# Gate products of 64 or 32 rows issued in pairs, with packed weights and a half-swapped copy

## The diff under test

The weights of a gate tile are packed as two full blocks (one for each of the two gates) and one block (gate tiles 0 and 2) or two blocks (gate tile 1) that hold the parts with 64 or 32 rows, loaded by three DMAs a unit instead of one. The products of 64 or 32 rows are issued alternately for the two gates, on different rows of the array: `a` runs over the three matmuls, `which` over the two gates. For 64 rows, the second gate needs conv tile 1 with its halves swapped; four DMAs in each group copy it, of the high and of the low part, ahead of two of the weight loads on their queue. The copies lie over two tiles of `C`, so the seed of conv tile 4 waits for gate tile 2, and the second group's copy for the fourth decay step. Both lists of stages and the four lists of steps are in a new order.

```diff
 STAGES0 = [
...
-    ('xr', 4, 0), ('xr', 4, 1), ('G', 2), ('mv', 1), ('xr', 5, 0), ('T', 0, 0), ('T', 0, 1), ('xr', 5, 1), ('T', 0, 2), ('T', 0, 3), ('PV', 0, 0), ('PV', 0, 1),
-    ('G', 3), ('PV', 0, 2), ('gate', 0), ('PV', 0, 3), ('G', 4), ('gate', 1), ('gate', 2), ('G', 5), ('gate', 3), ('gate', 4), ('gate', 5),
+    ('xr', 4, 0), ('G', 2), ('xr', 4, 1), ('T', 0, 0), ('mv', 1), ('T', 0, 1), ('xr', 5, 0), ('xr', 5, 1), ('T', 0, 2), ('PV', 0, 0), ('T', 0, 3), ('PV', 0, 1),
+    ('G', 3), ('gate', 0), ('PV', 0, 2), ('PV', 0, 3), ('G', 4), ('gate', 1), ('gate', 2), ('G', 5), ('gate', 3), ('gate', 4), ('gate', 5),
 ]
...
 def columns_of(unit):
 
-    return 2 * len(GATE_K[unit[1] % 3]) * P if unit[0] == "G" else 1024
+    if unit[0] == "G":
+
+        return (4 if unit[1] % 3 == 1 else 3) * P
+    return 1024
...
+SWAP_BEFORE = [("xr", 4), ("gate", 2)]
...
+        swap = [over("C", "swap0", [P, 2, S], f32r, 4 * 4 * S), over("C", "swap1", [P, 2, S], f32r)]
...
+            def load_gates(u):
+
+                j = UNITS[u][1] % 3
+                loaded, n = slot_loaded[SLOT[u]], len(GATE_K[j])
+                dst, src = slot(u).rearrange("p (b c) -> p b c", c=P), wst[u].rearrange("p (b c) -> p b c", c=P)
+                full = 0 if j == 0 else 1
+                sync.dma_start(dst[:, 0:2, :], src[:, full:2 * n:n, :]).then_inc(loaded, 16)
+                if j == 1:
+                    sync.dma_start(dst[32:P, 2:4, :], src[32:P, 0:2 * n:n, :]).then_inc(loaded, 16)
+                    sync.dma_start(dst[0:32, 2:4, :], src[0:32, 2:2 * n:n, :]).then_inc(loaded, 16)
+                else:
+                    half0, half1 = (slice(0, 64), slice(64, P)) if j == 0 else (slice(64, P), slice(0, 64))
+                    sync.dma_start(dst[half0, 2, :], src[half0, 1 - full, :]).then_inc(loaded, 16)
+                    sync.dma_start(dst[half1, 2, :], src[half0, n + 1 - full, :]).then_inc(loaded, 16)
+
+            def swap_halves(i):
+
+                sync.wait_ge(conv_split, 2 * (3 * i + 1) + 2)
+                if i:
+                    sync.wait_ge(lru_gated, 4)
+                    sync.wait_ge(bank_done, DONE["G", 2, 1, 1] + 1)
+                for n, (to, of) in enumerate(((slice(64, P), slice(0, 64)), (slice(0, 64), slice(64, P)))):
+                    for part, src in enumerate((conv_high[1], conv_low[1])):
+                        sync.dma_start(as32(swap[i][to, part, :]), as32(src[of, :])).then_inc(swapped[n], 16)
...
             def gates(j):
-                u, ks = UNIT["G", j], GATE_K[j % 3]
+
+                u, ks, i = UNIT["G", j], GATE_K[j % 3], j // 3
                 unit_here(u)
+                hi, lo, full = high(u), low(u), j % 3
                 for h in range(2):
-                    pe.wait_ge(conv_split, 2 * (j - j % 3 + ks[-1]) + h + 1)
                     hs = slice(h * HALF, h * HALF + HALF)
-                    for which in range(2):
-                        g = ("G", j, h, which)
-                        bank_free(g)
-                        for i, k in enumerate(ks):
-                            n = which * len(ks) + i
-                            ns = slice(n * P, n * P + P)
-                            last = passes(bank_of(g)[:, :], high(u)[:, ns], low(u)[:, ns], conv_high[k][:, hs], conv_low[k][:, hs],
-                                          i == 0, i == len(ks) - 1)
-                        last.then_inc(bank_done, 1)
+                    pe.wait_ge(conv_split, 2 * (3 * i + ks[-1]) + h + 1)
+                    out = [bank_of(("G", j, h, which))[:, :] for which in range(2)]
+
+                    def whole(first, last):
+
+                        for which in range(2):
+                            ns = slice(which * P, which * P + P)
+                            if first:
+                                bank_free(("G", j, h, which))
+                            passes(out[which], hi[:, ns], lo[:, ns], conv_high[full][:, hs], conv_low[full][:, hs], first, last)
+
+                    def partial(pieces, blocks, first, last):
+
+                        for which in range(2):
+                            if first:
+                                bank_free(("G", j, h, which))
+                        for a in range(3):
+                            for which in range(2):
+                                (rows, xh, xl), ns = pieces[which], slice(blocks[which] * P, blocks[which] * P + P)
+                                ins = T.matmul(out[which], (lo if a == 2 else hi)[rows, ns], (xl if a == 1 else xh)[rows, hs],
+                                               start=first and a == 0, stop=last and a == 2)
+                                if a == 2:
+                                    ins.then_inc(bank_done if last else rows_done, 1)
+
+                    if full == 1:
+
+                        top, tail = (slice(0, 32), conv_high[2], conv_low[2]), (slice(96, P), conv_high[0], conv_low[0])
+                        partial((top, tail), (2, 3), True, False)
+                        whole(False, False)
+                        rows_met[0] += 2
+                        pe.wait_ge(rows_done, rows_met[0])
+                        partial((tail, top), (2, 3), False, True)
+                    else:
+
+                        whole(True, False)
+                        pe.wait_ge(swapped[full // 2], 32 * (i + 1))
+                        here, there = (slice(0, 64), slice(64, P)) if full == 0 else (slice(64, P), slice(0, 64))
+                        partial(((here, conv_high[1], conv_low[1]), (there, swap[i][:, 0, :], swap[i][:, 1, :])), (2, 2), False, True)
...
+                if j == 4:
+
+                    act.wait_ge(*used(UNIT["G", 2]))
                 was_read(("xr", j, 1))
                 A.activation(C[:, j, :], XR[:, 3:3 + S], ACT.Identity, scale=col[:, 3, j:j + 1], bias=col[:, 4, j:j + 1]).then_inc(conv_seeded, 1)
```

More of the change, by code:

```diff
@@ L72 @@
 STAGES1 = [
[4 rows of a table removed]
[3 rows of a table added]
+    ('BT', 5), ('wot', 0, 1), ('wot', 0, 2), ('BV', 4), ('BV', 5), ('wot', 1, 1), ('wot', 0, 3), ('wot', 1, 2), ('wot', 1, 3), ('XN', 0),
 ]
@@ L111 @@
 VECTOR_STEPS0 = [
-    ('split', ('xr', 1)), ('ns', 0), ('squares',), ('scale', 0, 0), ('scale', 0, 1), ('msum',), ('mk', 0, 0), ('split', ('qm', 0, 0)), ('mk', 0, 1), ('taps', 0),
-    ('scale', 1, 0), ('toep',), ('split', ('qm', 0, 1)), ('scale', 1, 1), ('taps', 1), ('mk', 1, 0), ('scale', 2, 0), ('split', ('xr', 2)), ('split', ('G', 0)),
-    ('cut', 0), ('qm', 0, 0), ('cut', 1), ('scale', 2, 1), ('split', ('xr', 3)), ('constants',), ('qm', 0, 1), ('taps', 2), ('S', 0, 0), ('S', 0, 1), ('cut', 2),
@@ L115 @@
-    ('decay', 0), ('scale', 3, 0), ('split', ('G', 1)), ('scan', 0), ('S', 0, 2), ('S', 0, 3), ('mk', 1, 1), ('scale', 3, 1), ('split', ('xr', 4)), ('split', ('G', 2)),
-    ('taps', 3), ('decay', 1), ('scale', 4, 0), ('scale', 4, 1), ('scan', 1), ('cut', 3), ('split', ('xr', 5)), ('taps', 4), ('decay', 2), ('cut', 4), ('scale', 5, 0),
-    ('scan', 2), ('split', ('G', 3)), ('scale', 5, 1), ('split', ('gate', 0)), ('PV', 0, 0), ('taps', 5), ('split', ('gate', 1)), ('split', ('G', 4)), ('PV', 0, 1),
@@ L118 @@
[L118 to L121, removed]
+    ('split', ('xr', 1)), ('ns', 0), ('squares',), ('scale', 0, 0), ('scale', 0, 1), ('taps', 0), ('msum',), ('mk', 0, 0), ('mk', 0, 1), ('split', ('qm', 0, 0)),
@@ new lines @@
+    ('split', ('qm', 0, 1)), ('scale', 1, 0), ('scale', 1, 1), ('taps', 1), ('cut', 0), ('mk', 1, 0), ('toep',), ('split', ('xr', 2)), ('split', ('G', 0)), ('cut', 1),
+    ('qm', 0, 0), ('constants',), ('scale', 2, 0), ('qm', 0, 1), ('scale', 2, 1), ('split', ('xr', 3)), ('taps', 2), ('split', ('G', 1)), ('S', 0, 0), ('S', 0, 1),
+    ('cut', 2), ('decay', 0), ('S', 0, 2), ('mk', 1, 1), ('scale', 3, 0), ('S', 0, 3), ('scan', 0), ('scale', 3, 1), ('split', ('xr', 4)), ('taps', 3),
+    ('split', ('G', 2)), ('decay', 1), ('scan', 1), ('scale', 4, 0), ('scale', 4, 1), ('taps', 4), ('split', ('xr', 5)), ('cut', 3), ('decay', 2), ('cut', 4),
@@ new lines @@
+    ('scale', 5, 0), ('scan', 2), ('split', ('G', 3)), ('scale', 5, 1), ('PV', 0, 0), ('taps', 5), ('split', ('gate', 0)), ('split', ('gate', 1)), ('split', ('G', 4)),
+    ('PV', 0, 1), ('cut', 5), ('PV', 0, 2), ('PV', 0, 3), ('decay', 3), ('split', ('gate', 2)), ('scan', 3), ('y', 0), ('gate', 0), ('split', ('G', 5)), ('gate', 1),
+    ('decay', 4), ('split', ('gate', 3)), ('gate', 2), ('scan', 4), ('split', ('gate', 4)), ('gate', 3), ('decay', 5, 0), ('split', ('gate', 5)), ('gelu', 0),
+    ('split', ('wout', 0, 0)), ('times', 0), ('gate', 4), ('split', ('wout', 0, 1)), ('gate', 5), ('decay', 5, 1), ('y', 1), ('gelu', 1), ('scan', 5, 0), ('scan', 5, 1),
@@ L122 @@
+    ('times', 1), ('y', 2), ('y', 3), ('y', 4), ('split', ('wout', 0, 2)),
 ]
 SCALAR_STEPS0 = [
-    ('split', ('xr', 1)), ('squares',), ('ns', 0), ('nsb',), ('split', ('qm', 0, 0)), ('softplus',), ('seed', 0), ('msum',), ('split', ('qm', 0, 1)),
```

(46 more changed lines are left out.)

## The program it belongs to

```python
def _rglru_branch(xr, conv_w, conv_b, gx_w, gx_b, ga_w, ga_b, lam):
    xc = causal_conv(xr, conv_w) + conv_b               # (1, 1024, 768)
    xb = xc.reshape(B, S, 8, 96)                        # 8 blocks of 96 channels
    gate_x = sigmoid(einsum('bsnh,nhk->bsnk', xb, gx_w) + gx_b)
    gate_a = sigmoid(einsum('bsnh,nhk->bsnk', xb, ga_w) + ga_b)
    log_a = -8.0 * gate_a * softplus(-lam)
    a = exp(log_a)
    b = sqrt(-expm1(2.0 * log_a)) * gate_x * xc
    return scan(h = a * h + b)                          # over the sequence
```

## Where the time went without the edit

| | before |
|---|---|
| median of 3 runs | 533.12 us (532.51 to 552.29) |
| the profiled execution | 531.36 us |
| its span in the trace, slowest core | 529.6 us |
| spans of the eight cores | 526.3 to 529.6 us |
| granted TensorE clock, by core | 0.983 to 0.990 |
| TensorE busy | 483.9 us (91%) |
| VectorE busy | 421.9 us (80%) |
| ScalarE busy | 366.1 us (69%) |
| share of the chain that ended last | TensorE 78%, VectorE 10%, ScalarE 4%, DMA 4% |

### One profiled run, no edit

The page is one execution under the profiler, slowest core; times in us unless marked ns, Lnnn a source line. Parts: engine busy times, 40 slices in busy tenths (PEclk is TensorE's granted clock), DMA queues, the critical chain, the costliest instruction groups (busy, mean ns, idle before and its releaser), DMA issues.

```text
span 529.6 us, 7550 instructions; the slowest of 8 cores (526.3 to 529.6 us)
## 1 busy us (share of the span) xinstructions
PE 483.9 (91%) x2758; PEld 422.9 (80%) x2758; DVE 421.9 (80%) x636; ACT 366.1 (69%) x567; POOL 2.7 (1%) x12
## 2 busy tenths in 40 slices
PE   0899999999999858899999999999978879999994
PEld 0677878788888758799999999999955658888883
DVE  1787288976988998999999867686876589899983
ACT  4774048576888865776666655654789798999782
POOL 0000000000000001000000000000000000000000
PEclk9999999999999897899999999999999999999998
DMA  8932264032664294569777777777993469999941
GB/s 190 331 128 79 92 153 121 4 116 79 199 214 123 85 327 168 178 188 286 232 239 232 228 237 231 223 235 229 274 323 130 156 219 310 330 334 340 317 174 40
DMA packets 39937, 107.17 MB, mean 202 GB/s; under 512 B 3900, under 2 KB 16604, under 8 KB 39900
## 3 DMA queue, kind: packets, MB, share of 16 engines
q1 hardware_dynamic: 37408, 104.79, 62.5%
q10 hardware_dynamic: 2492, 1.90, 2.0%
HBM read 103.99 MB, written 1.11 MB: 198 GB/s over the span
## 4 chain that ended last, share of the span: by engine, by line
PE 78%; DVE 10%; ACT 4%; DMA 4%; issue 2%; SPq 1%; DVEq 0%; ACTq 0%
PE bank L678 21%; PE bank L598 14%; PE bank L600 14%; PE bank L599 13%; PE bank L679 9%; DMA Xp<-xT 3%; DVE ringl L1362 2%; DVE morel L1362 1%; PE bank L661 1%; PE bank L706 1%; ACT wh L1034 1%; PE bank L852 1%; DMA ring<-wst 1%; DVE CS L1362 1%; PE bank L790 1%
## 5 line engine op out<-in xcount | busy, mean ns | idle before, releaser
L1362 DVE TENSOR_TENSOR ringl<-ring,wh 128x1024 fp32r<-128x1024 f32 (+2 forms) x53 | 62.0, 1178 | 14.3 <-ACT wh L1034 13.5
L1034 ACT ACTIVATE wh<-ring 128x1024 fp32r<-128x1024 f32 (+2 forms) x53 | 53.8, 1021 | 27.4 <-DMA ring<-wst 20.4
L598 PE MATMUL bank<-HL,wh 128*128 128x512 f32 (+1 forms) x112 | 44.3, 396 | 15.6 <-DVE ringl L1362 13.5
L1362 DVE TENSOR_TENSOR morel<-more,wh 128x1024 fp32r<-128x1024 f32 (+1 forms) x45 | 53.4, 1208 | 4.1 <-ACT wh L1034 3.2
L678 PE MATMUL bank<-HLw,wh 128*128 128x384 f32 x176 | 52.5, 369 | 2.0 <-DVE CS L1362 2.0
L1034 ACT ACTIVATE wh<-more 128x1024 fp32r<-128x1024 f32 (+1 forms) x45 | 46.3, 1044 | 9.2 <-PE bank L679 6.1
L678 PE MATMUL bank<-hid,wh 128*128 128x384 f32 x176 | 50.5, 359 | 0.0
L599 PE MATMUL bank<-HL,wh 128*128 128x512 f32 (+1 forms) x112 | 42.7, 381 | 0.0
L600 PE MATMUL bank<-HL,ringl 128*128 128x512 f32 (+1 forms) x112 | 42.6, 380 | 0.0
L1042 ACT ACTIVATE half<-bank 128x192 f32<-128x192 f32 x52 | 17.1, 329 | 36.6 <-PE bank L679 36.1
L598 PEld LDWEIGHTS bank<-HL,wh 128*128 128x128 f32 x112 | 21.6, 193 | 21.9 <-issue 13.7
(11 more groups left out here) (344 smaller groups left out, 1401.1 us busy)
## 6 DMA issues: line engine op xcount, KB each, us to landing
ring<-wst SPq DMA_DIRECT2D x79, 512.0 KB, 5.0
more<-wst SPq DMA_DIRECT2D x64, 512.0 KB, 8.4
convslots<-wst SPq DMA_DIRECT2D x41, 512.0 KB, 5.0
Xp<-xT SPq DMA_DIRECT2D x8, 512.0 KB, 14.0
Hw<-HL SPq DMA_DIRECT2D x2, 768.0 KB, 5.5
C<-memT SPq DMA_DIRECT2D x2, 512.0 KB, 14.1
X<-xwin SPq DMA_DIRECT2D x1, 768.0 KB, 5.8
bias<-rep ACTq DMA_DIRECT2D x2, 384.0 KB, 10.8
```

The costliest lines, as they stand in the source:

```text
L598: T.matmul(out, lh, rh, start=first, stop=False)
L1034: A.activation(high(u)[:, cs], slot(u)[:, cs], ACT.Copy).then_inc(unit_hi, 1)
L1362: V.tensor_tensor(low(u)[:, cs], slot(u)[:, cs], as32(high(u)[:, cs]), ALU.subtract).then_inc(unit_split, 1)
```

## Expected

TensorE was taken to set the pace from 26 to about 170 us, then VectorE up to the output projection. The sum was 533.1 - 4.6 - 1.5 = 527.0 us, range 520 to 532.5.

## Timing with the edit

Run time stayed within half a per cent, down by 0.33%.

| | before | after |
|---|---|---|
| median of 9 runs each | 532.51 us | 530.82 us |
| ratio after / before | | 0.9967, 95% interval 0.9952 to 0.9982 |
| profiled execution | 531.36 us | 530.82 us |
| its span, slowest core | 529.6 us | 528.9 us |
| TensorE busy, slowest core | 483.9 us | 481.0 us |

The change makes the kernel 0.33% faster, 1.7 us. In some executions the cores of one die ran with a lower granted clock for a long stretch (0.81 from 207 to 370 us in one trace): the experiments' times are from executions without it, and where cores are compared, those with a mean granted clock over 0.96 are taken, with their number, also where a kernel had no other execution.

A forecast was written before the change was run, and what follows sets the result against it.

The forecast's parts named there:

- That a pair overlaps: Gate products: the two part-row matmuls of each of 48 pairs run together, taking about the time of one.
- it costs 1.2 slots of a full product: Gate products: a pair takes about 1.2 slots of 0.24 us, judged from the 64-row score products in the chain.
- 9.2 were forecast: Gate products: TensorE time saved by 48 pairs at 1.2 slots in place of 96 full products, 9.2 us.
- the saving of the first three gates, 4.6 us: First three gates, where TensorE was taken to bound: half of the 9.2 us saving, kept whole, 4.6 us.
- 1.5 us of the rest: Other half of the gate saving, where VectorE has under 1 us slack: 1.5 us kept by its last tile's earlier start.
- may cost some waits: Swapped copies, 1 MB twice on the queue of the loads: may cost some waits, given no number in the sum.
- the new order is worth nothing: New order of both lists of stages: counted as zero, since its effect shows in no row.
- The way to slower: Pairs don't overlap, and waits for copies and the fourth tile's seed add about 3 us: 536 us; over 2% slower 0.04.

## Review

### Why the prediction was wrong

The forecast was 527.0 us, 6.1 us faster; measured were 530.82 us, 1.7 us faster. The direction was right, but the sum was made of wrong parts, and that 530.82 us is no further off is luck: a gain and a loss that the sum left out nearly cancel. By the median core (24 to 144 cores of each kernel), from 527.9 us before to 526.6 after:

| part | forecast | measured |
|---|---|---|
| new order of the lists, gates as before | 0 | -5.5 us (layer 1's lists alone -2.8) |
| pairs instead of full products, no copies, new order | -6.1 us | -0.6 us |
| the swapped copies | "some waits", no number | +4.8 us |

**The main cause.** The new order makes the kernel faster, and the copies give most of it back. With all the lists in the new order and the gates as they were the kernel took 526.12 us, 4.7 us less than the full change. With the full change but no copies (the pairs then read the unswapped tile), the median core took 521.8 us in place of 526.6. The paired products by themselves neither help nor hurt clearly.

**That a pair overlaps: right; that it costs 1.2 slots of a full product: somewhat too little.** In the chain of core 1 after, six such products, three pairs, take 0.89 us, which is 0.89 / (3 x 0.235) = 1.27 slots.

```profile
121.49 0.89 PE bank L706 x6
```

Both matmuls of a pair start at the same 0.01 us. The Trainium skill, "TensorE: Matmul & The Clock Gate", Part 3: Packing small matmuls, says that matmuls in different row groups of the array run at the same time; the trace agrees. TensorE saves 7.2 us on the six gate tiles of a core (30.7 against 37.9, in the kernel without copies), where 9.2 were forecast. Over 48 pairs that is (96 - 7.2 / 0.235) / 48 = 1.36 slots a pair: the change between full rows and part rows costs too.

**That the saving of the first three gates, 4.6 us, is kept because TensorE is 100% busy there, and 1.5 us of the rest: wrong, and the step that failed; 0.6 us at most came of the 6.1.** TensorE was busy 30.0 of 30 us from 120 to 150 us, but in the new order VectorE's stream was just as tight: it waited over 4 us for the write of the position-bias table to land, and that write left at 81.5 us with full products and at 81.6 with pairs (core 1). With pairs and no copies VectorE's first scan began at 104.78 us, with full products at 104.64. TensorE merely arrived 2.02 us early at the next weights, waited, and ran its next products at 1.2 GHz, 0.43 us apart and not 0.23. The busy share said that TensorE never rested; it didn't say that others would follow if it went faster. VectorE, with 24 of 30 us busy, looked slack, but each of its waits was for one item in a fixed order.

**That the copies "may cost some waits", put at nothing in the sum: wrong, 4.8 us.** They stand in the middle of a chain. The chain of waits on core 1 after, from the queue's issue to the start of VectorE's work on conv tile 2:

```profile
77.03 0.24 PE bank L645
77.29 0.38 SPq L528
...
78.22 0.45 SPq L531
...
78.71 0.50 SPq L545
...
79.26 3.97 DMA swap<-low
...
83.27 1.01 PE bank L706 x4
...
84.32 0.05 ACT tmp L1152
84.38 11.39 DMA rep<-toep
...
95.88 0.06 DVE low L1535
```

The low part of conv tile 1 began at 72.8 us on this core and takes 1.2 us, but the copy is issued at 78.7, since it stands on the queue behind a load (line 528) that waits for a slot until the conv input product ends (line 645, 77.3 us). The copy takes 4.0 us, then the first half of the gate products runs, and ScalarE can evict it. In the new order the write of the position-bias table (rep<-toep) comes behind that eviction in ScalarE's list, so it can't leave before those products are done, and VectorE must wait for this write before it can make the low part of conv tile 2. So the write leaves at 84.4 us, and without copies at 81.6:

```profile
81.56 1.27 ACTq L1304 DMA_DIRECT2D rep<-toep  x1
```

With it VectorE's whole stream shifts: 95.9 against 93.2 us for that low part. In the old order the write left at 66.8 us and held nobody; how the gate work came to cost 2.2 us there is not shown. In the second group the copy of conv tile 4 took 9.1 us from its issue to its landing, beside weight loads:

```profile
139.41 1.15 DVE low L1535
140.58 0.49 SPq L545
141.11 9.10 DMA swap<-low
150.25 0.96 PE bank L706 x5
```

There the copy is issued at once behind VectorE's low part. TensorE has other products meanwhile and waits for it only 0.3 to 1.0 us, on seven of the eight cores, so how it comes to cost more isn't shown. With the first group's copies alone the median core took 524.7 us, so the first costs 2.9 us and the second 1.9 by this measure; the time of the whole kernel, that of its slowest core, hardly shows the second. With all copies made but gate tiles 0 and 3 not waiting for them, it took 524.5 us: 2.1 of the 4.8 us are those early waits, and 2.7 remain with the transfers. That the transfers get in the way of the table's write, which another engine issues, fits the Trainium skill, "DMA: Bandwidth & Descriptors", section Issuing engines are not separate DMA queues, by which DMAs started by ScalarE, SyncE or GpSimd interleave on the same 16 DMA engines; here that write, issued at the same time, let VectorE go 1.2 us later with the unread copies in flight.

**That the new order is worth nothing: wrong.** It was counted as zero since no row prices it. Layer 1's lists alone brought 2.8 us: from the norm statistics to the MLP 50.7 us in place of 53.5. The rest of the 5.5 us comes with layer 0's lists: 1.7 us are seen in the start of layer 0's MLP, 216.1 us in place of 217.8, and 1.0 us is not located.

**The way to slower: one half of it came true.** It needed pairs that don't overlap, which fell, and about 3 us for the copies and the fourth tile's seed; the copies alone cost 4.8. With the pairs and copies in the old order the median core took 530.1 us, 2.2 more than before. By that measure only the order kept the full change from being slower.

**The clock.** From 60 to 240 us the mean granted clock was 0.96 to 0.98 on the cores before and 0.92 to 0.94 after (core 5 before and core 0 after, window, TensorE's busy time, clock, DMA):

```profile
60.00:240.00 180.00, 166.85 (x935) 0.98 0.52 156
```

```profile
60.00:240.00 180.00, 163.08 (x918) 0.92 0.52 147
```

In that window TensorE spends at 1.2 GHz, by the mean of the eight cores, 10.7 us before, 14.1 with the new lists and the gates as they were, 17.9 with pairs and no copies, and 25.6 after. So 7.7 us of it go with the copies. How much of their 4.8 us that makes, and how much of it only follows from idle time, no run separates; not all of it costs, as the kernel with the new lists and full gates has more of it than the one before and is faster. Two of the stretches can be priced. The one behind the first copy's wait, 83 to 90 us, made six products on core 4 take 0.43 us each in place of 0.23, some 1.2 us, and on three cores it is twice as long. Another stands between 218 and 229 us, on six of eight cores after and on two of eight without copies: from the start of layer 0's MLP to layer 1's norm statistics it takes 154.5 us on the five cores after that have 3.4 us at 1.2 GHz there, and 152.9 and 153.1 us on the two without, some 1.5 us more.

### What to carry to other kernels

An engine that is busy all the time is not proven to be the limit: look whether the engine that feeds it would be ready earlier, and if both are level, expect nothing from speeding up one. Before adding a copy, follow what waits behind its consumer: here 4.0 us of copy stood ahead of one gate tile, whose eviction stood ahead of an unrelated write, whose landing released VectorE's whole stream. When a change mixes a new scheme with a new order, run the order alone: here it was worth 5.8 us and the scheme took 4.1 of it back.

### What the runs showed of the hardware

- The first pair behind full products starts 0.34 us before the second (84.60 and 84.94 us on core 4), the second 0.23 us before the third (85.17), and the next full product stands 0.33 us behind that (85.50). So inside a run a pair takes the time of one full product, and what is above one slot comes from the two ends of each run of three.
- On core 1 a copy of 256 KB within the core's on-chip memory landed 4.0 us after its issue at 79.3 us and 9.1 us after it at 141.1 us, beside weight loads. The DMA engines were busy 0.88 of the first stretch and all of the second; ahead of them, 0.31 from 60 to 79 us and 0.67 from 130 to 140.6 us.
- A single wait of about 2 us of a TensorE that is otherwise busy was followed by a stretch at 1.2 GHz on most cores: behind the copy on six of eight (waits of 1.8 to 3.7 us; the two without it had waited 1.9 and 1.8), behind VectorE's weights in the kernel without copies on seven of eight (1.8 to 2.4 us). With the old lists waits of 1.8 to 2.8 us for the copy were followed by one on two of eight only, so the length of the wait alone doesn't decide.
